# A hybrid encoder block on eight cores: attention score groups in another order, their weights turned one group behind

## The chip, the cores and the metric

The kernel runs on all 8 cores of one Trainium2 chip (two dies of four cores). Every core runs the same program on its own share of the rows, without talking to the others. The time is the device time of the slowest core in microseconds (us), as the median of several runs.

## What is computed

One layer of a streaming encoder: x and the output are 1024 rows (time steps) of 1024 columns in float32. One projection of the normalised x gives the inputs of two token mixers and their gates. The change touches the second mixer, stick-breaking attention with 8 heads of 128:

```python
z = jnp.einsum('bhtd,bhsd->bhts', qblk, kt).astype(jnp.float32) * scale
mask = key_pos[None, :] < q_pos[:, None]
log_1m = jnp.where(mask, jax.nn.log_sigmoid(-z), 0.0)
after = lax.cumsum(log_1m, axis=3, reverse=True) - log_1m
w = jnp.where(mask, jnp.exp(jax.nn.log_sigmoid(z) + after), 0.0)
return jnp.einsum('bhts,bhsd->bhtd', w.astype(vt.dtype), vt)
```

Row t reads only earlier rows s < t. The other mixer is a chunk-causal gated linear attention (GLA). Then come gates, an output projection, a gated input embedding and a last normalisation.

## The kernel before, in words

**Rows and groups.** Core c owns every eighth row: 16 rows of each of the 8 blocks of 128 rows. Its 128 own rows, times 8 heads, make 8 *score groups*: group g holds the 16 own rows of block g in all 8 heads (128 partitions), and its keys are the blocks 0 to g. So group 7 has 1024 scores per partition and group 0 has 128.

**Precision.** Most operands are split into a high and a low part (`HI`, `LO`, `PASSES`), and a product is three matmuls: high by high, high by low, low by high. ScalarE copies the high part (line 1075), VectorE or GpSimd subtracts it from the whole to get the low part (lines 1442 and 581).

**The score stage.** It begins once all queries are multiplied into the keys' weights (`QP`). For each group of `GROUPS`:

- TensorE, `sb_scores(g)` (line 924): the scores into PSUM area A or B in turn (`z`). An area is free again when VectorE has done its second read of the group that had it (line 1648).
- ScalarE (lines 1299, 1301, 1303): absolute value, exponential, logarithm into `T1[g]`.
- VectorE: a max-and-add with the scores (line 1636), a mask on the last block (1638), a running sum from the end (1646), a subtraction from the scores, which frees the PSUM area (1648), a cap on the last block (1650).
- ScalarE (line 1307): the exponential that completes the weights in `T2[g]`. In its own order it is issued after the three steps of the *next* group.
- TensorE, `turn_weights` (`transposes`, line 678): the weights are turned, four blocks at a time, into one of two PSUM banks `T0` and `T1` in turn. Every user of the two banks takes the next one in a fixed order, and must wait until the user two places ahead is taken.
- ScalarE, `high_turn`, and VectorE, `low_turn`: the high and low part of the turned weights go to `WT[:, g]`.

Every engine runs its instructions in the order in which the program writes them. All of this order is written by hand in the loops shown below; no planner decides it. Before, the groups go 7, 6, ..., 0, and the turn of a group stands two groups behind its scores on TensorE, on ScalarE and on VectorE.

**Memory that is used twice.** `T1[g]` and `T2[g]` lie over the queries of group g, `WT[:, g]` lies over the transposed input of block g (`HT`), which the scores of the groups g and above read. The first slices of normalised x for the value products (`hnf`, `hnh`, `hnl`) lie over `T1` and `T2` of groups 6 and 5, and a gain over those of group 7. SP loads them after the turns of groups 7, 6 and 5. GpSimd scales a slice twice, ScalarE takes its high part (`high_slice`), VectorE its low part (`low_slice`).

**The value products.** For each of 8 slices k of the columns: `weigh_sb(k, "w1", 1)` multiplies the slice by the weights of groups 4 to 7, `weigh_sb(k, "w0", 0)` by those of groups 0 to 3, `weigh_gla(k)` by the GLA scores. For k = 0 these are woven into the end of the score stage, with four *gate pieces* (`gate_pieces(GATES[0:1])` and so on, six matmuls of 512 columns each, line 694), which do not depend on the scores. The GLA scores are cast into high parts by ScalarE (`high_scores`) and low parts by VectorE (under `at_high`) in the same loops.

**After.** From k = 1 on the loop is the same before and after the change: products, gate pieces, `values`. Then four projections follow, whose weights are loaded in pieces as buffers come free.

Of the kernel before, what the change touches and what calls it, by code (L numbers as in the profile page):

```python
# [49 lines left out]
def hybrid_block(nc, consts, x, x_own, p_own, g_mix, w_in, wk_t, w_alpha, b_alpha, g_gla_out, w_out_gla, w_out_sb,  # L50
                 w_out, g_ple, w_ple_gate, w_ple, g_final, out):
    T, D = x.shape
    NB, KD = T // P, D // P
# [43 lines left out]
    GATES = [(n_, c_, k) for n_, c_ in (("gb", GB), ("ma", MA)) for k in range(KD)]  # L97
# [193 lines left out]
    with ExitStack() as ctx:  # L291
        def sem(name):
            return ctx.enter_context(nc.semaphore(name))
# [14 lines left out]
        def result(name, region, takers=1, split=False):  # L308
            filled[region] += 1
            halved[region] += split  # L310
            results[name] = (region, filled[region], halved[region], reads[region], reads[region] + takers)
            reads[region] += takers

        def turn(name, split=False, takers=1):
            result(name, f"T{turns[0] % 2}", takers, split)
            turns[0] += 1
# [5 lines left out]
        def w_rounds(g):  # L322
            return [(j0, min(4, g + 1 - j0)) for j0 in range(0, g + 1, 4)]
# [2 lines left out]
            turn(("diag", h))  # L326
            turn(("off", h))

        GROUPS = list(range(NB))[::-1]
        for b in range(NB):  # L330
            result(("x", b), "ABC"[b % 3], 1, True)
        result("ho", "C", 1, 2)
# [17 lines left out]
        for h in range(SH):  # L350
            result(("qp", h), "AB"[h % 2], 1, 2)
        for i, g in enumerate(GROUPS):
            result(("z", g), "AB"[i % 2])
            if i >= 2:
                for r in range(len(w_rounds(g + 2))):
                    turn(("w", g + 2, r), True)
        turn(("w1", 0))
        turn(("w", 1, 0), True)
        turn(("w", 0, 0), True)
        turn(("w0", 0))  # L360
        turn(("ah", 0), True)
        for k in range(1, KD):
# [19 lines left out]
        def at(name):  # L382
            return area[results[name][0]]
# [9 lines left out]
        def may_fill(eng, name):  # L393

            if results[name][3]:
                eng.wait_ge(taken[results[name][0]], results[name][3])
# [54 lines left out]
        z_abs, z_exp, z_ln, z_w = sem("z_abs"), sem("z_exp"), sem("z_ln"), sem("z_w")  # L451
# [209 lines left out]
        def _(pe):  # L661
# [23 lines left out]
            def multiply(piece, k, lhs, outs, width=D, slices=KD):  # L685

                per = D // width
                n = piece_of[piece, k // per]
                if k % per == 0:
                    is_split(n)  # L690
                o = (k % per) * width
                for a, b in PASSES:
                    for c, out_ in enumerate(outs):
                        mm = t.matmul(out_, lhs[:, a, k, :], weight(n, b, o + c * BANK, BANK),  # L694
                                      start=k == 0 and (a, b) == PASSES[0],
                                      stop=k == slices - 1 and (a, b) == PASSES[-1])
                if k % per == per - 1:
                    ends_piece(mm, n)
                return mm
# [209 lines left out]
            def gate_pieces(some):  # L909
                for name, _, i in some:  # L910
                    if i == 0:
                        may_fill(pe, name)
                    mm = multiply(name, i, hTo, halves_of(name))
                    if i == KD - 1:
                        fills(mm, name)
# [10 lines left out]
                                          stop=k == KD - 1 and (a, b) == PASSES[-1])  # L926
                fills(mm, ("z", g))

            def turn_weights(i):
                pe.wait_ge(z_w, i + 1)  # L930
                g = GROUPS[i]
                for r, (j0, n) in enumerate(w_rounds(g)):
                    transposes(("w", g, r), [T2[g][:, (j0 + j) * P:(j0 + j + 1) * P] for j in range(n)])

            is_taken(pe, ("qp", SH - 2))
            is_taken(pe, ("qp", SH - 1))
            for i, g in enumerate(GROUPS):
                if i == NB - 2:
                    gate_pieces(GATES[0:1])
                sb_scores(g)  # L940
                if i == NB - 1:
                    gate_pieces(GATES[1:2])
                if i >= 2:
                    turn_weights(i - 2)


            def weigh_sb(k, name, half):
# [50 lines left out]
            is_taken(pe, ("w", 4, 0))  # L998
            is_taken(pe, ("w", 4, 1))
            weigh_sb(0, "w1", 1)  # L1000
            turn_weights(NB - 2)
            gate_pieces(GATES[2:3])
            turn_weights(NB - 1)
            gate_pieces(GATES[3:4])
            is_taken(pe, ("w", 1, 0))
            is_taken(pe, ("w", 0, 0))
# [63 lines left out]
        def _(act):  # L1070
# [206 lines left out]
            def high_slice(k):  # L1277
                act.wait_ge(hn_scaled, k + 1)
                copy(hnh[k % 2][:, :, :], hnf[k % 2][:, :, :]).then_inc(hn_high, 1)

            def take_w1(k):

                is_full(act, ("w1", k))
                if k >= 2:
                    is_used(act, piece_of["wvb", k - 2])
                frees(copy(wh[k % 2][:, :, P // 2:P].rearrange("p h (g t) -> p h g t", t=OWN),
                           at(("w1", k))[:, :].rearrange("p (g h t) -> p h g t", h=SH, t=OWN)), ("w1", k))

            def high_scores(m0, m1):
                is_taken(act, ("diag", GH - 1))  # L1290
                for m in range(m0, m1):
                    copy(scores_of(ATh, m), scores_of(AT, m)).then_inc(at_high, 1)

            for i in range(NB + 2):
                if i < NB:
                    g = GROUPS[i]
                    a = T1[g][:, 0:(g + 1) * P]
                    is_full(act, ("z", g))
                    s.activation(a, z_of(g), ACT.Abs).then_inc(z_abs, 1)
                    act.wait_ge(z_abs, i + 1)  # L1300
                    s.activation(a, a, ACT.Exp, scale=-1.0).then_inc(z_exp, 1)
                    act.wait_ge(z_exp, i + 1)
                    s.activation(a, a, ACT.Ln, bias=1.0).then_inc(z_ln, 1)
                if 1 <= i <= NB:
                    g = GROUPS[i - 1]
                    act.wait_ge(ym, i)
                    s.activation(T2[g][:, 0:(g + 1) * P], T2[g][:, 0:(g + 1) * P], ACT.Exp).then_inc(z_w, 1)

                if i == NB:
                    high_scores(NB // 4, NB // 2)  # L1310
                if i >= 2:
                    g = GROUPS[i - 2]
                    for r, (j0, n) in enumerate(w_rounds(g)):
                        high_turn(("w", g, r), WT[:, g, j0:j0 + n, HI, :])
                if i == NB - 1:
                    high_scores(0, NB // 4)
                if i == NB:
                    take_w1(0)
                if i < HIGHS:
                    high_parts("gb", i)  # L1320
                if i == 3:

                    is_full(act, ("w", 7, 1))
                    frees(copy(ga_raw[:, :], at("ga")[:, :]), "ga")
                if i == NB - 3:
                    high_slice(0)

            def take_gate(name):

# [103 lines left out]
        def _(dve):  # L1433
# [192 lines left out]
                rest(hnl[k % 2][:, :, :], hnf[k % 2][:, :, :], hnh[k % 2][:, :, :]).then_inc(hn_low, 1)  # L1626

            before, cap = cst[:, C_BEFORE:C_BEFORE + P], cst[:, C_CAP:C_CAP + P]
            for i in range(NB + 2):
                if i < NB:  # L1630
                    g = GROUPS[i]
                    w, c = (g + 1) * P, g * P
                    z, a, y = z_of(g), T1[g][:, 0:w], T2[g][:, 0:w]

                    dve.wait_ge(z_ln, i + 1)
                    v.scalar_tensor_tensor(out=a, in0=z, scalar=0.0, in1=a, op0=ALU.max, op1=ALU.add).then_inc(sp, 1)
                    dve.wait_ge(sp, i + 1)
                    v.tensor_tensor(a[:, c:w], a[:, c:w], before, ALU.mult).then_inc(spm, 1)
                if i >= 2:
                    e = GROUPS[i - 2]  # L1640
                    for r, (j0, n) in enumerate(w_rounds(e)):
                        low_turn(("w", e, r), WT[:, e, j0:j0 + n, LO, :], WT[:, e, j0:j0 + n, HI, :])
                if i < NB:
                    dve.wait_ge(spm, i + 1)

                    v.tensor_tensor_scan(y[:, ::-1], a[:, ::-1], a[:, ::-1], 0.0, ALU.add, ALU.bypass).then_inc(cum, 1)  # L1646
                    dve.wait_ge(cum, i + 1)
                    frees(v.tensor_tensor(y, z, y, ALU.subtract), ("z", g))  # L1648
                    is_taken(dve, ("z", g))
                    v.tensor_tensor(y[:, c:w], y[:, c:w], cap, ALU.min).then_inc(ym, 1)  # L1650
                if i >= 2 and e % 4 == 2:
                    v.memset(WT[:, e, e + 1, :, :].bitcast(F32), 0.0)
                if i == NB - 3:
                    low_slice(0)
                if i == NB - 1:
                    for m in range(NB // 2):
                        dve.wait_ge(at_high, m + 1)
                        rest(scores_of(ATl, m), scores_of(AT, m), scores_of(ATh, m)).then_inc(at_low, 1)
# [157 lines left out]
```

## Time and profile before

| | |
|---|---|
| time, median of 3 runs | 446.27 us |
| lowest and highest run | 446.25 and 448.42 us |
| span of the profiled execution, slowest core (core 6) | 447.5 us |
| spans of all cores in it | 442.0 to 447.5 us |
| mean granted TensorE clock, core 6 | 0.962 of 2.4 GHz |
| TensorE matmuls busy, share of the span | 89% |
| VectorE, ScalarE, GpSimd busy | 59%, 51%, 44% |
| score stage, from the first score to the end of w0 of k = 0 | 167.2 to 239.2 us |

The profile shows one execution; the span runs from the first to the last instruction of a core, and no other time of that execution was recorded. A granted clock of 1.00 is 2.4 GHz and 0.50 is 1.2 GHz. A matmul counts as busy from its start to its modelled end, so that a busy TensorE is not TensorE at its peak. "idle before" a row is the time in which that engine stood still ahead of it, and "<-" names what ended it.

### The profile page before, as it was taken

Reading aid. Unit: us, or ns where it says so; the run is one execution under the profiler, and the core shown is the slowest. Engines: PE = TensorE matmul, PEld = TensorE weight load, DVE = VectorE, ACT = ScalarE, POOL = GpSimd, SP = SyncE. Lnnn points to the kernel's source line nnn. Section 1 sums busy time; section 2 is a strip of 40 time slices with the busy share of each in tenths; the row PEclk is TensorE's granted clock in tenths of the full one; section 3 lists DMA queues with packets and bytes.
Section 4 is the critical chain, followed back from the end, with each engine's and each line's share of the span. In section 5 each row is a group of like instructions: output and inputs, shape, how many; then the busy total and the mean of one; then the engine's idle time right before and its main releaser. Section 6 shows DMA issues by size and latency. Waiting matters only on the chain.

```text
span 447.5 us, 6577 instructions; the slowest of 8 cores (442.0 to 447.5 us)
## 1 busy us (share of the span) xinstructions
PE 399.1 (89%) x2222; PEld 345.5 (77%) x2222; DVE 264.3 (59%) x303; ACT 226.8 (51%) x341; POOL 197.5 (44%) x84
## 2 busy tenths in 40 slices
PE   0799999889999989899889999999999999678783
PEld 0676888678888968798769989899989987466673
DVE  2476789996771460658984353431211269679894
ACT  2897553461463550457565353323124397746474
POOL 4667453442262220234900606505347577485570
PEclk9999999956999999999999999999999999969998
DMA  7992511100497894012410766644428889989801
GB/s 175 324 234 69 141 47 48 40 7 4 112 290 201 233 300 135 1 40 56 142 47 1 242 188 224 197 129 115 139 66 273 273 205 291 301 263 293 288 7 48
DMA packets 36884, 69.24 MB, mean 155 GB/s; under 512 B 3250, under 2 KB 15922, under 8 KB 36852
## 3 DMA queue, kind: packets, MB, share of 16 engines
q1 hardware_dynamic: 36564, 68.57, 52.6%
q8 instruction: 18, 0.29, 0.3%
q10 hardware_dynamic: 288, 0.26, 0.2%
q14 instruction: 14, 0.11, 0.1%
HBM read 68.30 MB, written 0.52 MB: 154 GB/s over the span
## 4 chain that ended last, share of the span: by engine, by line
PE 49%; DVE 17%; DMA 10%; issue 9%; ACT 7%; SPq 4%; POOL 2%; DVEq 0%; ACTq 0%; POOLq 0%
PE psT L954 10%; PE psC L694 7%; PE psT L965 6%; PE psA L924 4%; DMA RAW<-in_w_in 4%; PE psA L816 3%; DVE LOW L581 3%; DMA RAW<-in_w_out_gla 3%; PE psB L975 3%; SPq L520 2%; PE psB L924 2%; PE psA L986 2%; PE psB L717 2%; DVE T L1646 2%; PE psA L717 2%
## 5 line engine op out<-in xcount | busy, mean ns | idle before, releaser
L581 POOL TENSOR_TENSOR LOW<-RAW,HIGH 128x1024 fp32r<-128x1024 f32 x48 | 131.5, 2748 | 189.9 <-ACT HIGH L1075 189.9
L1075 ACT ACTIVATE HIGH<-RAW 128x1024 fp32r<-128x1024 f32 x90 | 91.5, 1053 | 25.8 <-DMA RAW<-in_w_in 15.4
L581 DVE TENSOR_TENSOR LOW<-RAW,HIGH 128x1024 fp32r<-128x1024 f32 x42 | 76.0, 1828 | 18.3 <-ACT HIGH L1075 18.2
L954 PE MATMUL psT<-WT,hnh 128*128 128x512 f32 (+1 forms) x192 | 50.0, 347 | 0.8 <-DVE hnl L1442 0.8
L954 PEld LDWEIGHTS psT<-WT,hnh 128*128 128x128 f32 x192 | 34.0, 188 | 5.2 <-issue 0.9
L954 PE MATMUL psT<-WT,hnl 128*128 128x512 f32 (+1 forms) x96 | 33.2, 346 | 0.0
L924 PE MATMUL psA<-HT,QP 128*128 128x512 f32 (+1 forms) x144 | 28.5, 356 | 3.1 <-DVE T L1648 2.5
L924 PEld LDWEIGHTS psA<-HT,QP 128*128 128x128 f32 x144 | 23.7, 189 | 8.0 <-issue 4.4
L694 PE MATMUL psC<-HIGH,hTo 128*128 128x512 f32 x96 | 28.8, 399 | 0.0
L924 PE MATMUL psB<-HT,QP 128*128 128x384 f32 (+2 forms) x144 | 24.6, 328 | 1.4 <-DVE T L1648 1.4
L1442 DVE TENSOR_TENSOR hnl<-hnf,hnh 128x1024 fp32r<-128x1024 f32 x8 | 9.8, 1224 | 26.4 <-ACT hnh L1075 26.4
L924 PEld LDWEIGHTS psB<-HT,QP 128*128 128x128 f32 x144 | 22.9, 189 | 2.9 <-issue 1.8
L1075 ACT ACTIVATE hnh<-hnf 128x1024 fp32r<-128x1024 f32 x8 | 8.5, 1058 | 31.7 <-POOL hnf L657 31.7
L816 PE MATMUL psA<-HT,HIGH 128*128 128x512 f32 x64 | 24.1, 462 | 0.0
L614 POOL TENSOR_TENSOR ytmp<-Y,cst 128x1024 f32<-128x1024 f32 x4 | 11.6, 2906 | 27.2 <-DVE Y L1531 27.2
L1666 DVE COPY wh<-psT 128x512 f32<-128x512 f32 x8 | 5.5, 692 | 28.5 <-PE psT L954 28.5
L1442 DVE TENSOR_TENSOR ahl<-psT,ahh 128x512 fp32r<-128x512 f32 x8 | 5.5, 691 | 28.1 <-ACT ahh L1075 28.1
L816 PE MATMUL psB<-HT,HIGH 128*128 128x512 f32 x64 | 20.4, 400 | 0.0
L965 PE MATMUL psT<-ATh,hnh 128*128 128x256 f32 (+2 forms) x64 | 20.3, 317 | 0.0
L965 PE MATMUL psT<-ATl,hnh 128*128 128x256 f32 (+2 forms) x64 | 20.3, 317 | 0.0
L965 PE MATMUL psT<-ATh,hnl 128*128 128x256 f32 (+2 forms) x64 | 20.3, 317 | 0.0
L657 POOL TENSOR_TENSOR hnf<-hnf,gmix 128x1024 f32<-128x1024 f32 x8 | 19.1, 2393 | 1.1
(241 smaller groups left out, 949.1 us busy)
## 6 DMA issues: line engine op xcount, KB each, us to landing
RAW<-in_w_in SPq DMA_DIRECT2D x64, 512.0 KB, 6.5
xin<-in_x SPq DMA_DIRECT2D x8, 512.0 KB, 12.1
RAW<-in_wk_t SPq DMA_DIRECT2D x8, 512.0 KB, 5.1
hnf<-in_x SPq DMA_DIRECT2D x8, 512.0 KB, 6.5
RAW<-in_w_out_sb SPq DMA_DIRECT2D x8, 512.0 KB, 8.2
RAW<-in_w_out_gla SPq DMA_DIRECT2D x8, 512.0 KB, 14.4
RAW<-in_w_out SPq DMA_DIRECT2D x8, 512.0 KB, 6.5
RAW<-in_w_ple_gate SPq DMA_DIRECT2D x8, 512.0 KB, 6.1
```

Of the source, the lines that this page charges most:

```text
L581: ins_of(LOW[raw_slot[n]][:, :], raw(n)[:, :], HIGH[high_slot[n]][:, :].bitcast(F32), ALU.subtract).then_inc(w_low[on_pool(n)], 1)
L614: g.tensor_tensor(ytmp[i][:, :].rearrange("p (n e) -> p n e", e=CORES), Y[i][:, :].rearrange("p (n e) -> p n e", e=CORES), mine, ALU.mult) ...
L657: g.tensor_tensor(hnf[k % 2][:, :, :], hnf[k % 2][:, :, :], gain, ALU.mult).then_inc(hn_scaled, 1)
L694: mm = t.matmul(out_, lhs[:, a, k, :], weight(n, b, o + c * BANK, BANK), start=k == 0 and (a, b) == PASSES[0], stop=k == slices - 1 and (a ...
L717: mm = t.matmul(part_of(part)[:, :], lhs[:, a, k, :], weight(n, b, j * BANK + c0 - c * BANK, width), start=k == 0 and (a, b) == PASSES[0], ...
L816: mm = t.matmul(at(("k", h))[:, half * BANK:(half + 1) * BANK], weight(n, a, k * P, P), HT[:, 4 * half:4 * half + 4, b, k, :], start=k == ...
L924: mm = t.matmul(z_of(g, max(g + 1, 2))[:, j * P:e * P], QP[:, g, a, k, :], HT[:, j:e, b, k, :], start=k == 0 and (a, b) == PASSES[0], stop ...
L954: mm = t.matmul(at((name, k))[:, (g - 4 * half) * P:BANK], h_, WT[:, g:4 * half + 4, j, b, :], start=j == 0 and (a, b) == PASSES[0], stop= ...
L965: mm = t.matmul(at(("ah", k))[:, c:w], h_, (ATl if b == LO else ATh)[:, j * w + c:(j + 1) * w], start=j == 0 and (a, b) == PASSES[0], stop ...
L975: mm = t.matmul(at("o_b")[:, h * P:(h + 1) * P], wh[k % 2][:, h, :], raw(n)[:, h * P:(h + 1) * P], start=k == 0 and h % 4 == 0, stop=k == ...
L1075: return s.activation(out_, in_, ACT.Copy, scale=scale)
L1442: return v.tensor_tensor(dst, whole, high.bitcast(F32), ALU.subtract)
```

## The change

The groups are scored in the order 0, 1, 2, 7, 6, 5, 4, 3. The weights are turned in the order 7, 6, ..., 0. On TensorE the turn of group 7 now stands right behind the scores of group 6, that of 6 behind 5, that of 5 behind 4, and that of 4 behind the scores of 3 and a gate piece. The turns of 3, 2, 1 and 0 stand behind the first value product `w1` of k = 0. On ScalarE and VectorE the taking of a turned group stands at step i of the loop for group `TURNED[i - 5]`, two groups behind group 7 to 3's scores as before. The split of the first value slice moves from step 5 of the loops to step 8, the casts of the GLA scores from steps 7 and 8 to step 10 on ScalarE, and their low parts from step 7 to step 11 on VectorE. The gate pieces 0 and 1 move behind the last scores, and piece 2 behind the turn of group 1.

```diff
--- before.py
+++ after.py
@@ -326,7 +326,9 @@
             turn(("diag", h))
             turn(("off", h))
 
-        GROUPS = list(range(NB))[::-1]
+        GROUPS = [0, 1, 2, 7, 6, 5, 4, 3]
+        TURNED = list(range(NB))[::-1]
+        TURN_LAG = 5
         for b in range(NB):
             result(("x", b), "ABC"[b % 3], 1, True)
         result("ho", "C", 1, 2)
@@ -351,12 +353,11 @@
             result(("qp", h), "AB"[h % 2], 1, 2)
         for i, g in enumerate(GROUPS):
             result(("z", g), "AB"[i % 2])
-            if i >= 2:
-                for r in range(len(w_rounds(g + 2))):
-                    turn(("w", g + 2, r), True)
-        turn(("w1", 0))
-        turn(("w", 1, 0), True)
-        turn(("w", 0, 0), True)
+        for e in TURNED:
+            for r in range(len(w_rounds(e))):
+                turn(("w", e, r), True)
+            if e == NB // 2:
+                turn(("w1", 0))
         turn(("w0", 0))
         turn(("ah", 0), True)
         for k in range(1, KD):
@@ -926,22 +927,20 @@
                                           stop=k == KD - 1 and (a, b) == PASSES[-1])
                 fills(mm, ("z", g))
 
-            def turn_weights(i):
-                pe.wait_ge(z_w, i + 1)
-                g = GROUPS[i]
+            def turn_weights(g):
+                pe.wait_ge(z_w, GROUPS.index(g) + 1)
                 for r, (j0, n) in enumerate(w_rounds(g)):
                     transposes(("w", g, r), [T2[g][:, (j0 + j) * P:(j0 + j + 1) * P] for j in range(n)])
 
             is_taken(pe, ("qp", SH - 2))
             is_taken(pe, ("qp", SH - 1))
             for i, g in enumerate(GROUPS):
-                if i == NB - 2:
-                    gate_pieces(GATES[0:1])
                 sb_scores(g)
                 if i == NB - 1:
-                    gate_pieces(GATES[1:2])
-                if i >= 2:
-                    turn_weights(i - 2)
+                    gate_pieces(GATES[0:1])
+                if i >= TURN_LAG - 1:
+                    turn_weights(TURNED[i - TURN_LAG + 1])
+            gate_pieces(GATES[1:2])
 
 
             def weigh_sb(k, name, half):
@@ -998,9 +997,10 @@
             is_taken(pe, ("w", 4, 0))
             is_taken(pe, ("w", 4, 1))
             weigh_sb(0, "w1", 1)
-            turn_weights(NB - 2)
-            gate_pieces(GATES[2:3])
-            turn_weights(NB - 1)
+            for e in TURNED[NB // 2:]:
+                turn_weights(e)
+                if e == 1:
+                    gate_pieces(GATES[2:3])
             gate_pieces(GATES[3:4])
             is_taken(pe, ("w", 1, 0))
             is_taken(pe, ("w", 0, 0))
@@ -1291,7 +1291,7 @@
                 for m in range(m0, m1):
                     copy(scores_of(ATh, m), scores_of(AT, m)).then_inc(at_high, 1)
 
-            for i in range(NB + 2):
+            for i in range(NB + TURN_LAG):
                 if i < NB:
                     g = GROUPS[i]
                     a = T1[g][:, 0:(g + 1) * P]
@@ -1306,24 +1306,21 @@
                     act.wait_ge(ym, i)
                     s.activation(T2[g][:, 0:(g + 1) * P], T2[g][:, 0:(g + 1) * P], ACT.Exp).then_inc(z_w, 1)
 
-                if i == NB:
-                    high_scores(NB // 4, NB // 2)
-                if i >= 2:
-                    g = GROUPS[i - 2]
+                if i >= TURN_LAG:
+                    g = TURNED[i - TURN_LAG]
                     for r, (j0, n) in enumerate(w_rounds(g)):
                         high_turn(("w", g, r), WT[:, g, j0:j0 + n, HI, :])
-                if i == NB - 1:
-                    high_scores(0, NB // 4)
                 if i == NB:
+                    high_slice(0)
                     take_w1(0)
+                if i == NB + 2:
+                    high_scores(0, NB // 2)
                 if i < HIGHS:
                     high_parts("gb", i)
-                if i == 3:
+                if i == TURN_LAG:
 
                     is_full(act, ("w", 7, 1))
                     frees(copy(ga_raw[:, :], at("ga")[:, :]), "ga")
-                if i == NB - 3:
-                    high_slice(0)
 
             def take_gate(name):
 
@@ -1626,7 +1623,7 @@
                 rest(hnl[k % 2][:, :, :], hnf[k % 2][:, :, :], hnh[k % 2][:, :, :]).then_inc(hn_low, 1)
 
             before, cap = cst[:, C_BEFORE:C_BEFORE + P], cst[:, C_CAP:C_CAP + P]
-            for i in range(NB + 2):
+            for i in range(NB + TURN_LAG):
                 if i < NB:
                     g = GROUPS[i]
                     w, c = (g + 1) * P, g * P
@@ -1636,8 +1633,8 @@
                     v.scalar_tensor_tensor(out=a, in0=z, scalar=0.0, in1=a, op0=ALU.max, op1=ALU.add).then_inc(sp, 1)
                     dve.wait_ge(sp, i + 1)
                     v.tensor_tensor(a[:, c:w], a[:, c:w], before, ALU.mult).then_inc(spm, 1)
-                if i >= 2:
-                    e = GROUPS[i - 2]
+                if i >= TURN_LAG:
+                    e = TURNED[i - TURN_LAG]
                     for r, (j0, n) in enumerate(w_rounds(e)):
                         low_turn(("w", e, r), WT[:, e, j0:j0 + n, LO, :], WT[:, e, j0:j0 + n, HI, :])
                 if i < NB:
@@ -1648,11 +1645,11 @@
                     frees(v.tensor_tensor(y, z, y, ALU.subtract), ("z", g))
                     is_taken(dve, ("z", g))
                     v.tensor_tensor(y[:, c:w], y[:, c:w], cap, ALU.min).then_inc(ym, 1)
-                if i >= 2 and e % 4 == 2:
+                if i >= TURN_LAG and e % 4 == 2:
                     v.memset(WT[:, e, e + 1, :, :].bitcast(F32), 0.0)
-                if i == NB - 3:
+                if i == NB:
                     low_slice(0)
-                if i == NB - 1:
+                if i == NB + 3:
                     for m in range(NB // 2):
                         dve.wait_ge(at_high, m + 1)
                         rest(scores_of(ATl, m), scores_of(AT, m), scores_of(ATh, m)).then_inc(at_low, 1)
```

## Rows read from the trace of the kernel before

**Rows 1.** The page's part 4: the chain that ended last, by engine
```profile
PE 49%; DVE 17%; DMA 10%; issue 9%; ACT 7%; SPq 4%; POOL 2%; DVEq 0%; ACTq 0%; POOLq 0%
```

**Rows 2.** Core 6: length, busy us (instructions) of PE, PEld, DVE, ACT, POOL, clock, DMA
```profile
167.20:239.20 72.00, 66.90 (x373) 58.97 (x374) 46.53 (x59) 35.93 (x56) 22.80 (x8) 1.00 0.22 67
...
244.80:365.00 120.20, 119.42 (x738) 108.80 (x737) 39.69 (x40) 46.79 (x54) 56.30 (x24) 1.00 0.62 186
365.00:440.00 75.00, 62.60 (x292) 49.79 (x290) 62.32 (x47) 47.26 (x67) 47.89 (x17) 0.93 0.74 224
```

**Rows 3.** TensorE in order of time: start, us, what, [idle before <-releaser]
```profile
189.31 8.58 PE L924 MATMUL psA<-HT,QP 128*128 128x512 f32 x48 [1.30 <-DVE T L1648]
```

**Rows 4.** ScalarE in order of time, score stage
```profile
188.10 0.92 ACT L1299 ACTIVATE T<-psB 128x896 f32<-128x896 f32 x1 [5.35 <-PE psB L924]
...
191.02 1.04 ACT L1307 ACTIVATE T<-T 128x1024 f32<-128x1024 f32 x1
...
197.99 0.81 ACT L1299 ACTIVATE T<-psA 128x768 f32<-128x768 f32 x1 [4.98 <-PE psA L924]
...
200.86 0.94 ACT L1307 ACTIVATE T<-T 128x896 f32<-128x896 f32 x1
...
205.90 0.70 ACT L1299 ACTIVATE T<-psB 128x640 f32<-128x640 f32 x1 [2.19 <-PE psB L924]
...
208.18 0.83 ACT L1307 ACTIVATE T<-T 128x768 f32<-128x768 f32 x1
208.91 0.96 ACT L1075 ACTIVATE WT<-psT 128x512 fp32r<-128x512 f32 x2
...
212.34 0.60 ACT L1299 ACTIVATE T<-psA 128x512 f32<-128x512 f32 x1 [0.61 <-PE psA L924]
...
214.57 0.74 ACT L1307 ACTIVATE T<-T 128x640 f32<-128x640 f32 x1 [0.18 <-DVE T L1650]
...
222.96 1.06 ACT L1075 ACTIVATE hnh<-hnf 128x1024 fp32r<-128x1024 f32 x1
...
232.03 1.78 ACT L1075 ACTIVATE ATh<-AT 128x1024 fp32r<-128x1024 f32 x2
...
234.23 1.14 ACT L1075 ACTIVATE ATh<-AT 128x512 fp32r<-128x512 f32 x2
```

**Rows 5.** VectorE in order of time, score stage
```profile
183.24 2.20 DVE L1638 TENSOR_TENSOR T<-T,cst 128x128 f32<-128x128 f32 x1
...
189.27 0.29 DVE L1650 TENSOR_TENSOR T<-T,cst 128x128 f32<-128x128 f32 x1
...
209.60 1.16 DVE L1442 TENSOR_TENSOR WT<-psT,WT 128x512 fp32r<-128x512 f32 x2
210.67 1.48 DVE L1646 TENSOR_TENSOR_SCAN T<-T 128x640 f32<-128x640 f32 x1
...
219.96 0.69 DVE L1648 TENSOR_TENSOR T<-psA,T 128x512 f32<-128x512 f32 x1
...
226.89 1.22 DVE L1442 TENSOR_TENSOR hnl<-hnf,hnh 128x1024 fp32r<-128x1024 f32 x1
...
234.11 3.23 DVE L1442 TENSOR_TENSOR ATl<-AT,ATh 128x1024 fp32r<-128x1024 f32 x4
```

**Rows 6.** The chain that ended last, in order of time: one gate piece
```profile
229.83 1.39 PE psC L694 x6
```

**Rows 7.** GpSimd in order of time, score stage
```profile
182.90 2.39 POOL L581 TENSOR_TENSOR LOW<-RAW,HIGH 128x1024 fp32r<-128x1024 f32 x1 [19.37 <-ACT HIGH L1075]
```

**Rows 8.** Clock around waits: core 6 in stretches, core 7's TensorE and stretches
```profile
90.00:108.00 18.00, 16.50 (x60) 14.80 (x60) 15.84 (x29) 7.54 (x9) 5.63 (x3) 0.50 0.01 2
...
390.02 0.47 PE L717 MATMUL psA<-HIGH,onT 128*128 128x512 f32 x1 [3.77 <-DVE LOW L581]
...
391.00:393.00 2.00, 2.00 (x6) 1.52 (x6) 2.00 (x1) 1.70 (x2) 2.00 (x2) 0.50 0.65 245
...
394.00:396.00 2.00, 2.00 (x10) 1.67 (x9) 2.00 (x1) 0.59 (x1) 2.00 (x2) 1.00 0.77 249
```

## The prediction

> **What bounds the kernel now.** I read the chain that ended last first: TensorE holds 49% of it, the next engine 17% [rows 1]. So the question is in which stretches TensorE waits. The stretches show three answers [rows 2]. From the first score (167.2) to the end of the first value product's second half (239.2) TensorE is busy 66.9 of 72.0 us, at a granted clock of 1.00 (2.4 GHz): 5.1 us of waiting, and the change lies wholly in there. From 244.8 to 365 it is busy 119.4 of 120.2 us: whatever delay reaches that stretch passes through it. From 365 to 440 it is busy 62.6 of 75.0 us, with 12.4 us of waits.
>
> Then the engines of the score stage in order of time. On TensorE the longest wait is that of group 5's scores, 1.30 us, for VectorE's subtraction of group 7, which frees the PSUM area [rows 3]. It is not a wait for weights to turn: with two groups of lag those are long ready. On ScalarE [rows 4] the reader is to see the queue: absolute value, exponential and logarithm of the group just scored, and only then the exponential that completes the weights of the group before. VectorE's cap, its last step of group 7, ends at 189.27 + 0.29 = 189.56 [rows 5], but the exponential starts only at 191.02 and ends at 192.06: it stood behind group 6's three steps, which start at 188.10, when group 6's scores end.
>
> **What the change does to TensorE's waits.** Its work in the stage is the same instructions: the same scores, turns, gate pieces and products. So the sum is waits added less waits removed.
>
> *The order of the small groups first.* Groups 0, 1, 2 now take some 10 us at the start. Their chains (one block to three) are shorter than the scores of the next group, and I put their waits at 0; if the cover is thin, 0 to 1.3 us as for group 5 now. The waits among the small groups at the old end of the stage go: all of the stage's 5.1 us [rows 2] are removed.
>
> *The turn one group behind.* TensorE now asks for group 7's weights right after the scores of 6, for 6's after 5, 5's after 4, 4's after 3. It runs in order, so the next group's scores are queued behind that wait. SP's loads of the value slices wait for the turns of groups 7, 6 and 5 and are delayed with them; I cost that at nothing, since ScalarE asks for the first slice only after group 3's exponential, with the scores of 4 and 3 between. But ScalarE serves the just scored group's three steps first. Each wait is therefore at least the run of four ScalarE instructions, first start to last end [rows 4]:
> A, group 7 behind 6: 188.10 to 192.06, 4.0; with 0.1 at each end 4.2.
> B, 6 behind 5: 197.99 to 201.80, 3.8. Another queue comes behind it: ScalarE and VectorE still take the turned weights of a group two groups late, after that exponential, and the turn of 6 needs the PSUM bank that 7's turn filled. Two copies took 0.96 us, so one some 0.55 with its start; two of VectorE's rests 1.16, so one some 0.65 [rows 4, 5]. With gaps: 5.0.
> C, 5 behind 4: 205.90 to 209.01, 3.1, with the same two steps and gaps of 0.1: 4.6.
> D, 4 behind 3: 212.34 to 215.31, 3.0, with the two steps 4.4, less the gate piece of 1.39 that now stands ahead [rows 6]: 3.0.
>
> *The first value product.* It waits for the turned weights of group 4 and for the split of the first value slice, and both were moved behind ScalarE's last group. From the end of 4's turn: VectorE's scan of group 3 (an estimate of 1.2 from 1.48 for five blocks), its subtraction 0.7 and cap 0.3; ScalarE's exponential 0.6, the two copies 0.85, the slice's high part 1.04; VectorE's low part 1.22 [rows 4, 5]. With gaps 5.9, less gate piece 1 (1.4): E, 4.5.
>
> *Behind it.* ScalarE must take the product (0.6), copy 3 and 2 (0.55, 0.5), cast the four score blocks of the other branch (1.78 + 1.14) and copy 1 and 0; VectorE takes 1's rest, then makes the four score rests (3.23), and only then the rest of 0, which the second half waits for [rows 4, 5]. That is 8.7 us from the end of the product, against 4.0 of turns and gate pieces on TensorE: F, 4.7. Before, casts and rests lay beside other work.
>
> Waits: 4.2 + 5.0 + 4.6 + 3.0 + 4.5 + 4.7 = 26.0; less 5.1: **+20.9 us**. From below, ScalarE's runs alone (4.0 + 3.8 + 3.1 + 1.6), E, and nothing for F: 17.0, so +11.9. From above: VectorE's mask took 2.20 us while GpSimd ran its subtraction from 182.90 to 185.29 while the cap of the same shape took 0.29 [rows 5, 7], and GpSimd's scaling of the value slices now falls into groups 4 and 3: 1.9 each, and 1.3 for the small groups: 31.1, so +26.0.
>
> *The clock.* The waits that come are of 3 to 5 us, and the rows show what such a wait does. On core 7 TensorE waited 3.77 us before 390.02; the granted clock was 0.50 (1.2 GHz) in 391 to 393 and 1.00 again in 394 to 396 [rows 8]: some 3 us at half speed, 1.5 us lost. On core 6 the clock was 0.50 throughout 90 to 108, with TensorE busy 16.5 of 18 us [rows 8]: up to 9 us lost. In the score stage, with waits up to 1.30, it stayed 1.00 [rows 2, 3]. So each of A, B, C and F costs 1.5, D and E together, with under 2 us of work between them, twice that less a little, 2.8: **+8.8 us**. From below 0; from above, the clock down from A to F: some 36 us of work there at half speed, of which some 6 lie under waits, so +30.
>
> The Trainium skill, "TensorE: Matmul & The Clock Gate", section "The HAM clock gate", puts the ramp penalty under 1% of a typical kernel's span. By that the clock would cost under 4.5 us here and the time would be 467 to 472. The 18 us at half clock in 90 to 108 alone are worth more than that [rows 8].
>
> **Sum.** The profiled execution spans 447.5 us on its slowest core, 1.2 over the median of the runs (446.27); the terms are differences, and I add them to the median: 446.3 + 20.9 + 8.8 = **476.0 us**.
>
> The delay is not returned: 244.8 to 365 has no wait to absorb it [rows 2], and the loads there are released by TensorE's own progress.
>
> **Rivals.**
> 1. *The waits come, the clock stays at 2.4 GHz*: 467 us. For it: the stage's waits up to 1.30 left it there. Against: the row of 3.77 us. This is also where the page's rule leads. 18%.
> 2. *The clock falls at A and stays down until the stage is over*: up to 446.3 + 20.9 + 30 = 497. For it: 18 us on end at 0.50 in 90 to 108, with TensorE mostly busy. Against: core 7's return within 4 us. 13%.
> 3. *The tail takes up part*: TensorE waits 12.4 us after 365, partly for weights from DMA. If these loads ran ahead while TensorE is late, the time would be 455 to 465. Against: a load there starts when TensorE frees its buffer. 11%.
> 4. *Not slower*: the same mechanism in full, all 12.4 us taken up at the end, and the waits at their lower bound without a fall of the clock: 446.3 + 11.9 − 12.4 = 445.8. It decides only where waits added less removed, and clock, stay under 12.4 us. 5%.
> That the turn does not wait at all would need ScalarE to have finished the group behind before the next scores end; the queue in rows 4 excludes it.
>
> **How the numbers follow.** The forecast, 471 to 483, has 53%; the rivals 18, 13, 11 and 5. The likeliest gives 476. The range from 464 to 488 holds the forecast, rival 1, a third of rival 2 and a little of 3, some 8 in 10. Under 0.5% (2.2 us) a measurement of this kernel can't tell from no change. Only rival 4 is not slower: faster 2%, same 3%, slower 95%.
>
> **What the changed profile would show.** TensorE starts with groups 0, 1, 2 without a wait over 1.3 us, then 11 us and 10 us of 7 and 6; before the first transpose of group 7 a wait of about 4.2 for ScalarE's exponential; before 6's and 5's a wait of 4.5 to 5 ended by VectorE's rest; 3 before 4's; 4.5 before the first value product, ended by VectorE's low part; 3 to 5 in all between it and its second half, the last ended by VectorE's rest of group 0 behind four score rests. The clock shows 0.50 after several of these. From the second half on the trace is the old one, some 30 us later. It would be wrong if ScalarE completed a group's weights ahead of the next group's absolute value, if the small groups' chains stopped TensorE, if the clock stayed up or did not come back, or if the tail's waits shrank.

## The result, and the profile after

The changed kernel takes 494.44 us (490.67 to 495.38) against 447.33 us for the kernel before on the same chip: a ratio of 1.103 (1.097 to 1.109), 47.1 us more. The forecast was 476.0, with a range to 488. Ratios leave out runs in which one die shows a lower clock and a longer time; the medians hold all runs.

The profile after is of its slowest core, core 0 (489.1 us). First the spans and mean granted clocks of some cores. The spread is new: before, all eight lay within 442.0 to 447.5 us.

```profile
core 0: 489.1 us, clock 0.892
core 1: 488.3 us, clock 0.883
...
core 3: 473.4 us, clock 0.949
...
core 6: 488.5 us, clock 0.888
core 7: 486.5 us, clock 0.896
```

Two stretches of core 0: from the first score to the first GLA matmul of k = 0, and from there to the last value matmul (length, busy of PE, PEld, DVE, ACT, POOL, clock, DMA). Then the same two of core 3, and of core 6 before:

```profile
164.70:271.00 106.30, 81.72 (x385) 70.77 (x386) 44.91 (x59) 37.93 (x58) 18.77 (x8) 0.82 0.16 45
271.00:406.90 135.90, 135.90 (x754) 125.11 (x754) 40.24 (x40) 45.43 (x53) 54.51 (x24) 0.84 0.59 159
```

```profile
164.20:269.50 105.30, 79.03 (x385) 68.74 (x386) 44.92 (x59) 37.91 (x58) 18.81 (x8) 0.88 0.14 45
269.50:392.10 122.60, 122.42 (x754) 111.84 (x754) 40.14 (x40) 45.20 (x53) 54.57 (x24) 0.99 0.54 179
```

```profile
167.20:241.10 73.90, 68.80 (x385) 60.75 (x386) 46.53 (x59) 37.82 (x58) 22.80 (x8) 1.00 0.22 65
241.10:363.50 122.40, 121.62 (x755) 111.13 (x754) 40.02 (x40) 45.83 (x54) 54.80 (x24) 1.00 0.60 180
```

Against core 6 before, the score stage is 31.4 (core 3) to 32.4 us (core 0) longer. The value loop is as long as before on core 3 and 13.5 us longer on core 0, with the same 754 matmuls and no wait, at a clock of 0.84. So there are two losses: one in the stage on every core, one behind it on the cores whose clock is low.

TensorE's waits on core 3, in order of time (start, us, what, [idle before <-releaser]); they answer to [rows 3]:

```profile
199.60 1.54 PE L679 MATMUL psT<-cst,T 128*128 128x128 f32 x8 [4.30 <-ACT T L1307]
215.67 1.72 PE L679 MATMUL psT<-cst,T 128*128 128x128 f32 x7 [5.04 <-DVE WT L1439]
230.54 1.33 PE L679 MATMUL psT<-cst,T 128*128 128x128 f32 x6 [4.61 <-DVE WT L1439]
242.67 0.74 PE L679 MATMUL psT<-cst,T 128*128 128x128 f32 x5 [2.79 <-DVE WT L1439]
249.29 1.19 PE L953 MATMUL psT<-WT,hnh 128*128 128x512 f32 x2 [4.49 <-DVE hnl L1439]
265.84 1.19 PE L953 MATMUL psT<-WT,hnh 128*128 128x512 f32 x2 [3.69 <-DVE WT L1439]
```

These are A to F of the prediction. And ScalarE ahead of A, which answers to [rows 4]: the exponential of group 7's weights is again the fourth in the queue, ending at 199.35.

```profile
195.40 0.92 ACT L1299 ACTIVATE T<-psA 128x896 f32<-128x896 f32 x1 [4.93 <-PE psA L925]
...
198.31 1.04 ACT L1307 ACTIVATE T<-T 128x1024 f32<-128x1024 f32 x1
```

The clock on core 6, in stretches that answer to [rows 8]. Up to the first wait it is 1.00, the wait and what follows show the fall to 0.50 (a mean of 0.66 in 201 to 206), and then it does not come back to 1.00 for long: in 290 to 370 it is 0.81, with TensorE busy without a break; in 372 to 390, 1.00 again.

```profile
164.00:197.00 33.00, 32.29 (x175) 28.41 (x173) 18.23 (x21) 11.64 (x19) 10.20 (x4) 1.00 0.21 66
197.00:201.00 4.00, 0.06 (x1) 0.00 (x0) 2.25 (x3) 3.66 (x4) 0.00 (x0) 1.00 0.00 0
201.00:206.00 5.00, 4.64 (x18) 4.13 (x19) 4.05 (x5) 0.11 (x1) 0.00 (x0) 0.66 0.27 102
...
290.00:370.00 80.00, 80.00 (x434) 73.48 (x433) 23.47 (x24) 25.16 (x29) 28.49 (x13) 0.81 0.44 145
372.00:390.00 18.00, 18.00 (x117) 16.74 (x116) 3.29 (x5) 6.53 (x8) 9.69 (x5) 1.00 0.61 211
```

### The profile page after: what moved, and what is told of

Read it like the earlier page. It is cut to its first block, busy times and chain, and to the rows that moved or that the text cites. A ratio compares the mean times of both kernels' runs of the same rounds, so it can differ in the third digit from the quotient of the medians.

```text
span 489.1 us, 6576 instructions; the slowest of 8 cores (473.4 to 489.1 us)
## 1 busy us (share of the span) xinstructions
PE 421.5 (86%) x2222; PEld 365.7 (75%) x2222; DVE 267.3 (55%) x303; ACT 226.5 (46%) x341; POOL 193.7 (40%) x84
## 4 chain that ended last, share of the span: by engine, by line
PE 56%; DVE 14%; issue 10%; ACT 9%; DMA 8%; POOL 0%; SPq 0%; DVEq 0%; ACTq 0%; POOLq 0%
PE psT L953 13%; PE psT L964 7%; PE psC L695 6%; PE psB L925 6%; PE psA L925 5%; PE psB L974 3%; DMA RAW<-in_w_in 3%; PE psA L817 3%; DVE LOW L582 3%; DMA xin<-in_x 3%; PE psA L985 3%; DMA RAW<-in_w_out_gla 3%; PE psT L679 2%; PE psC L890 2%; PE psB L718 2%
## 5 line engine op out<-in xcount | busy, mean ns | idle before, releaser
L953 PE MATMUL psT<-WT,hnh 128*128 128x512 f32 (+1 forms) x192 | 57.7, 391 | 6.8 <-DVE hnl L1439 3.5
L953 PEld LDWEIGHTS psT<-WT,hnh 128*128 128x128 f32 x192 | 40.2, 225 | 12.9 <-issue 7.9
L953 PE MATMUL psT<-WT,hnl 128*128 128x512 f32 (+1 forms) x96 | 37.2, 387 | 0.0
L655 POOL TENSOR_TENSOR hnf<-hnf,small 128x1024 f32<-128x1024 f32 x8 | 15.2, 1898 | 43.5 <-DMA hnf<-in_x 43.5
L925 PE MATMUL psB<-HT,QP 128*128 128x512 f32 (+1 forms) x144 | 32.0, 385 | 0.0
L925 PEld LDWEIGHTS psB<-HT,QP 128*128 128x128 f32 x144 | 26.6, 209 | 4.4
L925 PE MATMUL psA<-HT,QP 128*128 128x384 f32 (+2 forms) x144 | 26.5, 345 | 0.7 <-DVE QP L1439 0.6
L953 PEld LDWEIGHTS psT<-WT,hnl 128*128 128x128 f32 x96 | 21.6, 225 | 2.4
L679 PE MATMUL psT<-cst,T 128*128 128x128 f32 x36 | 7.1, 338 | 17.6 <-DVE WT L1439 13.0
L695 PEld LDWEIGHTS psC<-HIGH,hTo 128*128 128x128 f32 x96 | 19.2, 211 | 3.3
```

Of the source, the lines that this page charges most:

```text
L655: g.tensor_tensor(hnf[k % 2][:, :, :], hnf[k % 2][:, :, :], rs, ALU.mult).then_inc(hn_part, 1)
L679: mm = t.transpose(at(name)[:, j * P:(j + 1) * P], src, ident)
L925: mm = t.matmul(z_of(g, max(g + 1, 2))[:, j * P:e * P], QP[:, g, a, k, :], HT[:, j:e, b, k, :], start=k == 0 and (a, b) == PASSES[0], stop ...
L953: mm = t.matmul(at((name, k))[:, (g - 4 * half) * P:BANK], h_, WT[:, g:4 * half + 4, j, b, :], start=j == 0 and (a, b) == PASSES[0], stop= ...
```

## Experiments

Each series ran on one chip with the kernel before beside it.

**Fill the waits (e2).** If the clock is all the loss above the waits, TensorE kept busy in the waits must lose only the waits.

```diff
+            def fill(region, n):
+                for _ in range(n):
+                    t.matmul(area[region][:, 0:BANK], hTo[:, HI, 0, :], hTo[:, HI, 0:4, :], start=True, stop=True)
+            FILLS = {4: ("B", 13), 5: ("A", 21), 6: ("B", 20), 7: ("A", 11)}
...
+                if i in FILLS:
+                    is_taken(pe, ("z", GROUPS[i - 1]))
+                    fill(*FILLS[i])
                 if i >= TURN_LAG - 1:
...
+            fill("A", 19)
             pe.wait_ge(hn_low, 1)
...
             gate_pieces(GATES[3:4])
+            fill("A", 14)
```

> The changed kernel, with matmuls whose results nobody reads put into TensorE's six long waits of the score stage (13 to 21 matmuls of 512 columns, into PSUM that the next group overwrites). The order, the turns and every wait for ScalarE and VectorE stay. Theory: all that the change costs above 20.9 us is the clock, first the fall to 0.50 in the waits and then a granted clock of 0.81 that these falls bring and that lasts some 150 us on part of the cores. Then the clock stays at 1.00 from 110 to 380 us on all cores and the time is 465 to 470. Rival 1: 0.81 comes with the new order (the large groups back to back on all cores) or with load as such: then it is there still or earlier, and the time is 475 to 490. Rival 2: 0.81 is chance: then about 494 less some 9 for the falls.

Measured: 471.25 us against 449.98 for the kernel before, +21.3, and no core at 0.81 in its trace. That is just above the theory's 465 to 470 and below both rivals. But the changed kernel itself was not in this series, and no other kernel of the series showed the long stretch, so this run alone does not say what brings 0.81.

**The turn one group behind, in the old order (e3).**

```diff
-                if i >= 2:
-                    turn_weights(i - 2)
+                if 1 <= i <= NB - 2:
+                    turn_weights(i - 1)
```

> The kernel before, groups 7 to 0, with the turn alone moved: on TensorE a group's weights are turned right behind the scores of the next group; ScalarE and VectorE take them where they did. Theory (waits bring the falls, falls bring 0.81): waits of 4.2, 5.0, 4.6, 4.4, 3.5 and 2.5 us before the turns of 7, 6, 5, 4, 3 and 2, less the old 5.1, about 19; falls 8 to 9; and 0.81 on part of the cores: 475 to 490. Rival (the new order of the groups brings 0.81 or most of the loss): the waits alone, 465 to 474, and no 0.81.

Measured: 478.01, +28.0, and no core at 0.81. Its six waits sum to 25.8 us, 20.7 more than the old 5.1, which leaves 7.3 for the six falls. The waits and falls came without the new order; the part of the theory that falls bring 0.81 did not show here.

**The turn two groups behind, in the new order (e1).**

```diff
-                if i >= TURN_LAG - 1:
-                    turn_weights(TURNED[i - TURN_LAG + 1])
+                if i >= TURN_LAG:
+                    turn_weights(TURNED[i - TURN_LAG])
             gate_pieces(GATES[1:2])
+            turn_weights(TURNED[NB - TURN_LAG])
```

> The changed kernel with its order, but each turn of 7, 6 and 5 on TensorE one group later (two groups behind, as before the change), and that of 4 behind gate piece 1. Waits A, B, C go, D becomes about 1; the wait before the first value product grows to 6 and that before its second half stays at 4.5: 11.6 less 5.1, +6.5; two falls of the clock, 3 to 4: 455 to 459, and no 0.81 if it takes many falls. Rival (the order itself costs, or any fall brings 0.81): 465 to 475.

Measured: 465.44, +15.5; A, B and C are gone, the rest is larger than expected (us in total, times, longest):

```profile
PE psT L954 <- DVE hnl L1440: 7.0, 1, 7.0
PE psT L954 <- DVE WT L1440: 3.7, 1, 3.7
PE psT L679 <- DVE WT L1440: 3.5, 2, 2.8
...
PE psB L925 <- DVE T L1646: 1.4, 1, 1.4
```

With 0.4 and 0.2 for two small ones, 16.2 us of waits less 5.1 is 11.1; the other 4.4 is left for the falls. So 15.5 us remain with the turns two groups behind, nearly half of the 33.6 that the change itself loses in a series without 0.81 (e5). Its two largest waits, 10.7 us, stand before the two halves of the first value product and are ended by the low part of the first value slice and by VectorE's rest of a turned group; the split of that slice and the casts ahead of that rest are what the change moved behind the last group. That they make this half is argued from these rows: moving them back was not tried.

**One wait (e4).** The same edit as e3, for group 7 alone.

> The kernel before with one turn alone moved: that of group 7, right behind the scores of group 6. One wait of 4.2 us, and the old wait of 1.30 behind it goes: +2.9; one fall of the clock, +1.5: about 451.5. If one fall is enough for 0.81 on a pair of cores, 460 to 465.

Measured: a ratio of 1.010 (1.004 to 1.017), +4.7. The stage's waits are 8.6 us in place of 5.1: the wait of 4.30 comes, the old 1.30 goes, and one of 0.3 behind it becomes 0.9. That leaves 1.2 for one fall, less than the interval; in the trace the stage's matmuls take 70.3 to 71.4 us on the eight cores, 1.5 to 2.6 more than core 6's 68.8 before. No core at 0.81 in the trace.

**The change itself again (e5), half of the waits filled (e6, e7).** e6 keeps the first two fills of e2, e7 the other four.

> The changed kernel itself once more, on the chip that runs the next three. If 0.81 belongs to the change: again 490 to 496, with 0.81 on two or more cores from about 210 us on. If it belongs to the chip or the hour of the first measurement: 476 to 482, which is before + 21 (waits) + 9 (falls to 0.50), and no core at 0.81.

> The changed kernel with idle matmuls in its first two long waits only (before the turns of 7 and 6, 13 and 21 matmuls). The falls of the clock there go, 3 us; those of the last four waits stay. If the first two falls, in the densest part of the stage, start 0.81: 3 us less than the changed kernel without 0.81, 473 to 478. If it is the later falls: as the changed kernel with 0.81, less 3.

> The other half: idle matmuls in the last four waits (before the turns of 5 and 4 and the two halves of the first value product), the first two left empty. If the first two falls start 0.81: 485 to 492 with 0.81. If not: 21 for the waits and 3 for two falls, 472 to 476.

Measured, against 449.38: the change 482.98, a ratio of 1.072 (1.069 to 1.076), with no core at 0.81: +33.6 us instead of the +47.1 of the first measurement. The first two filled: 478.39, 4.6 less; the other four filled: 475.08, 7.9 less. Together 12.5, nearly what all six give in e2 (1.072 less 1.046 of 449.4 is 11.8): each fall has its own price, here about 2 us, and the prices add up.

**Gate pieces in the old waits (e8).** The kernel before, with gate piece 1 behind the scores of group 1 and piece 2 ahead of those of group 0.

> The kernel before, with its gate pieces moved into its own waits: piece 1 behind the scores of group 1, piece 2 ahead of those of group 0. The waits of 1.2, 1.1 and 1.1 us there are covered in part: 1 to 2.5 us faster than before. Rival: VectorE's chain of the last groups sets the end of the stage, and the waits only move behind the first value product: no change.

Measured: 448.00 against 449.38, a ratio of 0.997 (0.996 to 0.998). Two waits of 1.1 us are covered and one of 1.1 appears behind the first value product, for ScalarE's copy of it. It is 1.4 us under the kernel before, less than the bound of 0.5% that the prediction set: no gain is claimed.

**Where does 0.81 come from (e9 to e13)?**

> The changed kernel a third time, on whichever chip it gets. Twice its time differed by 11 us, with a granted clock of 0.81 from about 210 to 385 us on four to eight cores the first time and without it the second. If 0.81 belongs to a chip: 490 to 496 or 480 to 484, alike in nearly all runs. If it is drawn anew in each run: both in one series.

> The changed kernel with idle matmuls in its six long waits, on the same chip as the third measurement. If 0.81 needs falls and rises of the clock: before + 20 to 22, also where the changed kernel shows 0.81. If 0.81 is the chip's alone: it is here too, before + 33.

> The old order with the turn one group behind, on the same chip. If 0.81 comes with repeated falls on that chip, here too: before + 40. If it is of the new order: before + 28, as the first time.

Measured, against 450.40: the change 483.03, the filled one 472.59, the old order with lag one 479.86. All three had stretches of 0.81 of up to some 30 us ahead of and behind the waits of the score stage, the filled one too; one of them begins at 146 to 150 us on all eight cores, ahead of all these waits. The kernel before had mean clocks of 0.91 to 0.95 in this series, lower than in the others. The long stretch came in none.

> The changed kernel a fourth time. The 12 us between the first series and the two later ones are a granted clock of 0.81 in some 150 us on four to eight cores; whether it comes again is open. With it: before + 45 to 48; without it: before + 32 to 34.

> The changed kernel with its six long waits filled by idle matmuls, beside the fourth measurement. If that one shows the long stretch of 0.81 and this one does not (before + 21), the stretch needs the falls and rises of the clock; if this one shows it as well (before + 33), it does not.

Measured, against 447.97: the change 495.13 again, a ratio of 1.110 (1.106 to 1.113), and the filled one 470.63. In every one of the change's seven runs at least two cores showed mean clocks of 0.83 to 0.90; the lowest in the filled kernel's four was 0.966, in the nine of the kernel before 0.956. The clock of the filled kernel's slowest core, in the stretch of the score stage and of the value loop:

```profile
164.00:250.00 86.00, 81.64 (x428) 69.77 (x427) 43.34 (x54) 29.94 (x46) 18.79 (x8) 1.00 0.22 64
250.00:380.00 130.00, 127.89 (x777) 115.51 (x776) 42.95 (x46) 47.26 (x58) 51.93 (x22) 1.00 0.49 159
```

On one chip, then, 24.5 us (495.13 less 470.63) hang on whether TensorE is kept busy in six waits. In this series the long stretch of 0.81 came with the falls of the score stage, and only with them.

**Which falls, and does the order matter (e14 to e18)?**

> The first two long waits filled, as before. In the fourth series the granted clock went to 0.81 some 6 us after the first fall. If the first two falls start it: before + 28 to 29 and no core at 0.81 over a long stretch, also where the next kernel shows it. If any falls do: before + 38 to 43.

> The last four long waits filled, the first two left. If the first two falls start 0.81 on this chip: before + 36 to 41, with 0.81 from about 210 us on two or more cores. On a chip without it: before + 26.

> The old order with the turn one group behind, which has six falls too. If 0.81 needs only falls: before + 40 to 45 where the kernel above shows it. If the new order is needed as well: before + 28.

> The changed kernel itself, to tell which sort of series this is: before + 45 to 48 with the long stretch of 0.81, or before + 32 to 34 without it, in which case the three above say nothing on it.

Measured, against 450.67: 478.92, 476.19, 479.83, and the change 483.51. The change did not show the long stretch, so the three say nothing on it; they repeat the prices of the falls (4.6 and 7.3).

> The old order with the turn one group behind, once more. The two series in which the changed kernel showed the long stretch of 0.81 had the kernel before at 447.3 and 448.0 us, the three others at 449.4 to 450.7. If the kernel before is at 447 to 448.5 here: falls alone start the stretch if this kernel shows it (before + 40 to 45), and the new order is needed as well if it does not (before + 28). If the kernel before is at 449 or more, a kernel without the stretch says nothing.

Measured: 493.57, a ratio of 1.100 (1.093 to 1.108) to the kernel before, at 447.6 to 450.9 in five runs. The old order shows the long stretch too. Core 2, from ahead of the first wait to the value loop:

```profile
164.00:190.00 26.00, 22.97 (x106) 19.12 (x104) 9.76 (x10) 6.29 (x7) 2.39 (x1) 1.00 0.32 85
190.00:196.00 6.00, 4.17 (x16) 3.64 (x17) 4.86 (x5) 2.52 (x3) 3.34 (x1) 0.72 0.22 71
196.00:200.00 4.00, 4.00 (x19) 3.29 (x18) 0.68 (x1) 0.00 (x0) 0.53 (x1) 0.98 0.09 29
204.00:208.00 4.00, 0.00 (x0) 0.00 (x0) 1.47 (x3) 3.54 (x6) 0.00 (x0) 0.63 0.01 2
215.00:218.00 3.00, 3.00 (x22) 3.00 (x22) 0.00 (x0) 0.00 (x0) 0.00 (x0) 0.81 0.00 0
...
270.00:360.00 90.00, 90.00 (x474) 82.15 (x473) 28.60 (x30) 30.35 (x36) 28.86 (x12) 0.81 0.45 136
```

So the stretch comes without the new order. Which of the falls starts it was not separated. Nor are the new falls needed everywhere: in three of its nine runs in this series the kernel before, too, had two neighbouring cores at mean clocks of 0.90 to 0.91, the other six at 0.96 to 0.97, and took 460.0 to 461.1 us. No trace of these runs was kept. If the level was 0.81, the 0.06 of mean clock that is missing makes it about a third of the span, some 150 us (an estimate), as long as the stretch here.

## Why the prediction was wrong, point by point

*The waits.* A to F were forecast as 4.2, 5.0, 4.6, 3.0, 4.5 and 4.7; core 3 shows 4.30, 5.04, 4.61, 2.79, 4.49 and 3.69. With 0.8 and 0.4 ahead of the last and 0.2 among the small groups at the start that is 26.3, against 26.0. The releasers are those forecast. Filled, the change measures 21.3, 22.2 and 22.7 us over the kernel before in three series, against +20.9. This half held.

*The tail.* Almost nothing was given back: from the last value matmul to the end core 0 takes 82.2 us, core 6 took 84.0 before, 1.8 us of some 47. Rivals 3 and 4 fall.

*The clock: the step that failed.* "So each of A, B, C and F costs 1.5, D and E together ... 2.8: +8.8 us" was too small in two ways. The falls cost 10.4 to 12.5 us (483.03 less 472.59 is 10.4, and e6 and e7 add up to 12.5; core 3 shows it directly, with 79.0 us for the stage's 385 matmuls that took core 6 68.8 before): about 2 us each where 1.5 was forecast. And the forecast took the return to 1.00 from the row of core 7 [rows 8] as the end of the matter, with no term for a clock that did not come back, though it named that as a sign of being wrong. In two of five series of the change the clock of some cores went to 0.81, a level that none of the prediction's rows had, and stayed there, but for the falls, for some 150 to 190 us, far past the stage. That is the 13.5 us of core 0's value loop, and nearly the whole difference between 495.13 and 483.03. In a series without the stretch the change is at 483.0 to 483.5, inside the range and 7 us over the forecast; in one with it, at 494 to 495. The trace of the kernel before holds no such stretch on any core, and what starts it stays open.

One reading was also too wide. That the clock stayed at 1.00 in the old score stage, with waits up to 1.30 [rows 2, 3], holds for core 6. On cores 0, 1 and 3 of the same execution it fell to 0.50 once, for some 3 us (all of 229 to 231 on core 0), behind waits of 1.2, 1.1 and 1.1 us that lay within some 7 us, and their stage has 1.5 to 1.6 us more of busy time than core 6's, which had the same waits. So short waits close together brought a fall on some cores as well.

*The rivals.* Rival 2 came closest in time (497) for a wrong reason: the clock did not stay at 0.50 until the stage was over, it went on at 0.81 when the stage was over. Rival 1, a clock that costs nothing, is what the filled kernels give (470.6 to 472.6). The Trainium skill's rule in "TensorE: Matmul & The Clock Gate", section "The HAM clock gate", of a ramp penalty under 1% of a typical kernel's span led there. The trace and runs do not agree: the falls alone cost 10.4 us, 2.3% of 450.40, and with the long stretch the clock costs 24.5 us, 5.5% of 447.97.

## What to carry to other kernels

Price a wait of TensorE like those here, of 2 to 6 us, at its length and 1 to 2.5 us for the fall of the clock (1.2 in e3, 2.0 to 2.3 in e6 and e7). In some series a run of such waits went with a slower dense stretch behind it as well: compare the cores' spans and clocks, and the length of a stretch with no wait in it, before looking for a lost dependency. Work that nobody needs, put into the waits, tells in one run what the waits cost and what the clock costs. Before a consumer is moved one step nearer to its producer, read what the producer's engine does first in that step, and which buffer its next round waits for.

## What the runs showed of the hardware that was not expected

A third granted clock, 0.81, between 0.50 and 1.00. In the value loop it made the same 754 matmuls 135.9 us long instead of 122.6. In the profiled execution of the first series it was on cores 0, 1, 6 and 7 and not on 2 to 5, which had the same waits; so it came on neighbouring pairs rather than on a die, and the falls alone are not enough for it. The Trainium skill, same page and section, names this level (13/16) as a limit on peak current that takes a whole die once three of its cores run dense matmuls, while the load lasts. The level agrees. The rest does not, and the measurement decides: eight cores in dense matmuls stayed at 1.00 before (122.4 us of the value loop) and in the filled kernel of e13, and on core 6 the stretch ended at 371 us with TensorE still busy.

In the three traces with the long stretch, 0.81 set in some 8 to 28 us behind the first fall of the stage; in the series of e9 to e11, where stretches of up to some 30 us came at other places and in the filled kernel too, it did not wait for these falls. What starts it stays open, and why two chips, or two moments, differ as well. The kernel before was at 447.3 and 448.0 in the two series in which the change showed the stretch, and at 449.4 to 450.7 in the three in which it did not. The old order with lag one gave 478.0, 479.9 and 493.6 in three series that the record puts on a chip of the same number; if that is one chip, it is the moment.
